# Second block: z's weights loaded into v's slot, the first exponentials ahead of z's first split, and a PSUM bank shared by turned probabilities and decay matrices

## What was changed

z's weights go to v's slot, the two halves of the output projection to q's and k's slots, and the experts' ring starts at z's slot. In the first turn of the head loop ScalarE does the first group's exponentials after one split unit (k's last) and ahead of the next (z's first); before, they came after both units and after q's drain. Of an attention group with two turned blocks, the second block is turned into bank 4, which the decay matrices use; before, it took its turn in banks 5 to 7.

```diff
@@ psum_plan
             for kt in range(tag[2] + 1):
-                job(tag + ("pT", kt), (5, 6, 7))
+                job(tag + ("pT", kt), (4,) if kt else (5, 6, 7))
             if h == 1:
                 for tt in range(TT):
                     job(("z", tt), (2 + tt,))
@@
 Z_UNIT_AT = (1, 3, 5, 7)
+SLOT_OF = {"z": "v", "out0": "q", "out1": "k"}
 SPLIT_AT = {0: 2, 1: 2, 2: 1}
@@ build
         for n, (key, pieces, job) in enumerate(weight_plan(a)):
-            s = n % SLOTS
+            s = chunks[SLOT_OF[key[0]],][0] if key[0] in SLOT_OF else n % SLOTS
@@
         def stream_slot(i):
-            return (len(loads) + i) % SLOTS
+            return (chunks["z",][0] + i) % SLOTS
@@ ScalarE's program
             for h in range(SH):
                 wait_drained(act, ("Ab", h))
                 dec_e.fire(run(seg[:, h % 2, :], seg[:, h % 2, :], ACT.Exp))
-                split_weights(SPLIT_AT.get(h, 0))
+                if h == 0:
+                    split_weights(1)
+                    exps(GROUPS2[0])
+                split_weights(SPLIT_AT.get(h, 0) - (h == 0))
                 if h < 2:
                     (take_q, take_k)[h](1)
-                if h == 0:
-                    exps(GROUPS2[0])
                 if h % 2:
                     evacuate_probs(GROUPS2[h // 2])
```

## The program it belongs to

```python
def _hybrid_mixer(h, w_in, b_in, conv_w, conv_b, a_log, d_skip, ssd_norm_g, w_out):
    proj = jnp.einsum('bsd,de->bse', h, w_in) + b_in
    z, xbc, dt_raw, q, k, v, f_raw = _split_cols(proj, IN_SIZES)
    xbc = jax.nn.silu(_causal_dwconv(xbc, conv_w, conv_b))
    xs, bm, cm = _split_cols(xbc, ...)
    dt = jax.nn.softplus(dt_raw)
    a = -jnp.exp(a_log)
    y = _ssd_scan(xs, dt, a, bm, cm, d_skip).reshape(bsz, s, SSD_INNER)
    y = y * jax.nn.silu(z)
    ...                                    # normalized in two groups
    log_f = jax.nn.log_sigmoid(f_raw)
    y_att = _forgetting_attention(q, k, v, log_f)   # softmax(q k / 8 + F[t] - F[s], causal) v
    merged = jnp.concatenate([y_ssd, y_att], axis=-1)
    return jnp.einsum('bse,ed->bsd', merged, w_out)
```

## Baseline

| what | value |
|---|---|
| time, median of 3 runs | 911.22 us (910.18 to 912.51) |
| profiled execution: own time, span | 910.99 us, 909.2 us |
| mean granted TensorE clock | 0.949 |
| PE busy | 823.3 us, 91% of the span |
| DVE busy | 562.4 us, 62% |
| ACT busy | 456.8 us, 50% |
| chain that ended last, by engine | PE 81%, DVE 8%, ACT 4%, issue 3%, DMA 3% |

### Profiler output for the unedited kernel

One profiled execution on the slowest core, in us unless ns is written; L12 is line 12 of the kernel. 1 busy time (PEld: TensorE's weight loads), 2 busy tenths in 40 slices (PEclk: granted clock), 3 DMA queues, 4 the chain that ended last, 5 costly groups with the idle time before them and its releaser, 6 DMA issues.

```text
span 909.2 us, 11259 instructions
## 1 busy us (share of the span) xinstructions
PE 823.3 (91%) x4360; PEld 656.5 (72%) x4360; DVE 562.4 (62%) x891; ACT 456.8 (50%) x738; POOL 66.3 (7%) x112
## 2 busy tenths in 40 slices
PE   4999989899998989887896799999999999999993
PEld 3677887667797759676643688888777767777772
DVE  3173774527377468744515665445467988888896
ACT  2235663323566455534502253344357777777773
POOL 1214021011402000021100000000000000000000
PEclk9999988899998989997997799999999999999998
DMA  9652243445225054143101652555458998998961
GB/s 315 166 195 93 94 147 48 139 141 185 97 90 185 24 209 137 49 151 128 48 0 47 277 185 93 185 185 185 185 200 304 351 346 308 363 349 311 362 252 47
DMA packets 54932, 163.07 MB, mean 179 GB/s; under 512 B 10080, under 2 KB 22624, under 8 KB 50784
## 3 DMA queue, kind: packets, MB, share of 16 engines
q1 hardware_dynamic: 45264, 156.09, 47.3%
q10 hardware_dynamic: 9456, 5.74, 2.9%
q0 software_dynamic: 160, 0.52, 0.2%
HBM read 161.30 MB, written 1.05 MB: 179 GB/s over the span
## 4 chain that ended last, share of the span: by engine, by line
PE 81%; DVE 8%; ACT 4%; issue 3%; DMA 3%; POOL 0%; ACTq 0%; DVEq 0%; POOLq 0%
PE bank L731 15%; PE bank L1134 13%; PE bank L1136 12%; PE bank L1135 12%; PE bank L754 4%; PE bank L756 3%; PE bank L755 3%; PE bank L1073 3%; PE bank L787 3%; DMA weight_ring<-in_w_in 2%; DVE unit_low L1252 2%; PE bank L1115 2%; PE bank L942 2%; PE bank L944 2%; PE bank L943 2%
## 5 line engine op out<-in xcount | busy, mean ns | idle before, releaser
L1252 DVE TENSOR_TENSOR unit_low<-weight_ring,unit_high 128x1024 fp32r<-128x1024 f32 x256 | 310.6, 1228 | 133.5 <-ACT unit_high L1791 130.5
L1791 ACT ACTIVATE unit_high<-weight_ring 128x1024 fp32r<-128x1024 f32 x256 | 268.9, 1063 | 185.2 <-PE bank L1136 123.0
L1134 PE MATMUL bank<-unit_high,sorted_high 128*128 128x512 f32 x320 | 129.9, 406 | 5.5 <-DVE unit_low L1252 5.4
L1135 PE MATMUL bank<-unit_low,sorted_high 128*128 128x512 f32 x320 | 126.8, 396 | 0.0
L1136 PE MATMUL bank<-unit_high,sorted_low 128*128 128x512 f32 x320 | 126.5, 395 | 0.0
L731 PE MATMUL bank<-weight_ring,normed_T 128*128 128x296 f32 (+4 forms) x320 | 98.4, 468 | 0.8 <-DVE normed_T L1248 0.8
L754 PE MATMUL bank<-tokens_high,unit_high 128*128 128x256 f32 x320 | 91.3, 285 | 0.1
L756 PE MATMUL bank<-tokens_high,unit_low 128*128 128x256 f32 x320 | 88.8, 278 | 0.0
L755 PE MATMUL bank<-tokens_low,unit_high 128*128 128x256 f32 x320 | 88.8, 278 | 0.0
L731 PEld LDWEIGHTS bank<-weight_ring,normed_T 128*128 128x128 f32 x320 | 62.7, 198 | 32.1 <-issue 17.4
L1134 PEld LDWEIGHTS bank<-unit_high,sorted_high 128*128 128x128 f32 x320 | 60.8, 190 | 24.9 <-issue 5.7
(11 more groups left out here) (266 smaller groups left out, 1124.5 us busy)
## 6 DMA issues: line engine op xcount, KB each, us to landing
weight_ring<-in_w_gate SPq DMA_DIRECT2D x16, 2048.0 KB, 7.6
weight_ring<-in_w_up SPq DMA_DIRECT2D x16, 2048.0 KB, 7.7
weight_ring<-in_w_down SPq DMA_DIRECT2D x16, 2048.0 KB, 7.9
weight_ring<-in_w_in SPq DMA_DIRECT2D x12, 2048.0 KB, 8.5
weight_ring<-in_w_out SPq DMA_DIRECT2D x6, 2048.0 KB, 7.9
weight_ring<-in_w_in SPq DMA_DIRECT2D x4, 1536.0 KB, 10.0
weight_ring<-in_w_in SPq DMA_DIRECT2D x4, 1024.0 KB, 7.5
weight_ring<-in_w_in SPq DMA_DIRECT2D x2, 1184.0 KB, 7.9
```

What stands on the lines that cost most here:

```text
L1134: pe.matmul(dst[:, :], t_hi, w_hi, start=first, stop=False)
L1135: pe.matmul(dst[:, :], t_hi, w_lo, start=False, stop=False)
L1252: return V.tensor_tensor(out_, whole, high.bitcast(F32), ALU.subtract)
L1791: return nc.scalar.activation(out_, in_, func, **kw)
```

## Measured

New time over old: 0.994, so faster.

| what | before | after |
|---|---|---|
| time, median of 5 runs | 910.18 us (908.75 to 912.51) | 903.16 us (902.6 to 904.6) |
| ratio after to before, 95% interval | | 0.994 (0.9917 to 0.9963) |
| profiled execution: own time, span | 910.99 us, 909.2 us | 902.6 us, 900.8 us |
| mean granted TensorE clock | 0.949 | 0.954 |
| PE busy | 823.3 us | 819.6 us |

The kernel became faster. The medians are 7.0 us apart; the ratio says 5.5 us, with an interval of 3.4 to 7.6.

What follows compares the result with a forecast made beforehand. TensorE was taken to bound the kernel, waiting for weights at the second block's head loop. 911.2 - 4.1 (z's wait) - 1.5 (clock) - 0.4 + 0.6 (bank) = 905.8 us, range 902.8 to 909.0.

Steps and rivals of the forecast that it cites:

- z's wait: Start of the second block's head loop: z's weights arrive earlier, k's second bank drains sooner, TensorE goes on 4.1 us sooner.
- The exponentials ahead of z's unit: ScalarE, head loop's start: first exponentials at about 399.9 to 401.6, then z's unit to 402.6; no separate size given.
- The clock: TensorE after the idle time ahead of 412: shorter gap keeps more of 2.4 GHz, 1.5 us net of a later dip.
- The shared bank: Bank 4 in the head loop: about 0.4 us saved at the second turning, 0.6 us charged at the last.
- The other transfers: The two other weight loads: over 35 us to spare, so no cost counted.

## Afterwards

### Why the prediction was right on the total and wrong on one term

The main cause is the slot. With only the slots changed (z's weights in v's slot, the output projection in q's and k's), the kernel took 899.67 us against 909.77 us of the unchanged kernel beside it (ratio 0.9882, 0.985 to 0.9913), and the head loop went from 59.83 to 52.69 us. z's load was then issued 5.0 us ahead of the loop's first subtraction instead of 5.6 us behind it, and no trace with it there waits for the transfer. With all three parts the ratio is 0.994 (0.9917 to 0.9963), so the other two together seem to give some of that back, though the two intervals almost touch. In the traces the order of the exponentials costs 1.3 us at z's first unit, and the shared bank loses about 2 us at one place and gains about as much at two others.

- **z's wait: right.** The forecast was that z's first unit of matmuls would start 4.1 us sooner, because k's second PSUM bank, which it needs, is drained sooner. Between the loop's first subtraction and that unit the traces show 20.54 us before and 16.26 us after, 4.28 us less. The 5.2 us counted from z's first unit on ScalarE to the end of k's drain came out at 5.1, of which 1.23 are a wait for VectorE's subtraction that the forecast does not name.
- **The exponentials ahead of z's unit: not a part of the gain.** The forecast took their order as given and did not price the other one. In the changed kernel ScalarE is idle for 4.50 us until the maxima that the exponentials need are there. With the order put back (and the bank as before) it splits z's first unit and copies q's bank in that wait; z's first unit of matmuls then comes after 14.92 us, 1.3 us sooner than with the exponentials first. The order alone, on the kernel before, took 908.64 us, a ratio of 0.999 (0.996 to 1.0021): z's unit still waits for its transfer.
- **The clock: right in kind; its later price is not shown.** 1.5 us were counted for the higher clock, net of a later dip. z's unit and what follows it up to the fourth head's broadcast went from 7.41 to 5.07 us, 2.34 us less. Twelve extra matmuls in the idle time ahead of the unit, on the kernel before, brought that part to 4.99 us, so it is the idle time that costs there. The Trainium skill, "TensorE: Matmul & The Clock Gate", section "HAM oscillation — how this bites in real kernels", tells of a kernel in which waits for transfers make TensorE start its next burst at the lower clock. The trace agrees: 2.75 us idle, then a granted clock of 0.53 before; 0.89 us idle, then 1.00 after. The dip behind the second turning (TensorE's transposes of an attention group's probabilities, the second time in the loop) cost 1.15 us in the pair of traces. But a clock of 0.50 comes with that turning in all seven traces, and the part from there to the sixth head's broadcast took 9.06 to 10.60 us, in no order that follows slots, order or bank. So that loss is not shown to come from the change.
- **The shared bank: the step that failed.** The forecast was 0.4 us saved at the second turning and 0.6 us lost at the last. The saving is 0.32 us. The loss in the loop is 2.10 us: the last turning starts 1.31 us instead of 0.22 us after its head's broadcast, because it waits for VectorE to read the decay matrix out of bank 4, and after that wait the clock falls to about half (0.51 over the 3.4 us that follow), so the transposes, the products of a head and the first matmul of z's last unit lose 1.0 us more. The forecast charged part of the wait and nothing for the clock, though it charged just that for the gap ahead of z. It also left out what comes next. The output projection follows a further wait of about 2 us, and its first 32 matmuls took 13.83 and 13.84 us in the two traces with bank 4, at the full clock from their start, and 15.47 to 16.89 us in the five without, at 0.50 to 0.72 over the first 6 us. That gives 1.64 us back in this pair. The saving, the loss and this gain add up to 0.1 us lost, close to the 0.2 forecast; this is luck, as two terms that the forecast did not have cancel. The times do not speak against it: with the bank alone changed, on the kernel before, the ratio is 1.0007 (0.9985 to 1.003). Why the output projection keeps the full clock behind bank 4 is not shown. The Trainium skill, "Perfetto Trace Analysis", section "Matmuls", says that independent groups of matmuls should rotate through different banks, so that draining one overlaps the next. Both sides of it are here: 0.32 us saved where the new bank is drained sooner, 1.1 us of waiting where it is shared with a group still to be drained.
- **The other transfers: right.** The two halves of the output projection, issued at 393.47 and 400.46, take about 8 us and are needed at 444.18.
- **The sum.** 905.8 us was forecast, 5.4 us under the time before; 903.16 us was measured, 7.0 us under by medians, 5.5 us by the ratio. The two traces give the loop 3.49 us and the output projection's first 32 matmuls 1.64, 5.13 in all. So the sum came out with its largest term right, with the clock's 1.5 us between the 2.34 gained at z's unit and the 1.19 left if the later dip is counted, and with the bank's term by luck. For the kernel with only the slots changed the traces give 7.07 us over the same part, and the medians 10.1 (7.9 to 13.6 by the ratio's interval). A part of that gap may be the transfer: where z stood in q's slot, it took 8.45, 8.86, 9.83 and 9.72 us in four traces, and the kernel before was profiled with the shortest, while with v's slot no trace waits for it. How much it makes in the median was not measured, so it stays open.

### What to carry to other kernels

In a ring of weight slots, see which slot's last reader ends first, and give a load that is waited for that slot and not the next one in turn; here the wait was then gone for this load and for all that was queued behind it. Before a bank is shared between two kinds of work, follow every use of it in the order of the engines' lists: a bank that is free early in one turn can be the last to come free in another. Price a short idle time of TensorE with the clock that follows it, also where the wait is new and small. And read on behind the stretch that the change is in: here the loop alone would have made the shared bank look at least 1.6 us too dear.

### What was not expected of the hardware

At the loop's end of the changed kernel TensorE waited 0.45 us, did one matmul, waited 0.93 us, and ran the next 3.4 us at a granted clock of 0.51; in the kernel with the bank taken back, with the wait of 0.45 us and none behind it, the clock stayed at 1.00. At the output projection it was the other way round: after 1.98 us idle the changed kernel ran its first 6 us at 1.00, and after 1.99 us idle the kernel with the bank taken back ran them at 0.50. And 0.89 us idle ahead of z's first unit left the clock at 1.00.

The 2 MB transfer of z took 8.6 us in each of the three traces in which no other weight load ran beside it (v's slot), and 8.45 to 9.83 us in the four in which the next load was issued about 7 us behind it (q's slot).
